# Strassen's seven products for the down projection of two of the four hidden parts, in one run of 26 pairs a layer

**Profiler page.** How to read it: one execution, slowest core, us unless ns; L and a number is a source line. 1 busy time by engine, 2 the same in 40 slices (tenths; PEclk the granted TensorE clock), 3 DMA queues, 4 the chain that set the end, 5 groups by cost and what they waited for, 6 DMA issues and landing times.

```text
span 2325.0 us, 37973 instructions
## 1 busy us (share of the span) xinstructions
PE 2313.3 (99%) x14360; PEld 2078.9 (89%) x14360; DVE 1737.7 (75%) x2847; ACT 1131.9 (49%) x1944; POOL 308.1 (13%) x305
## 2 busy tenths in 40 slices
PE   9999999999999999999999999999999999999998
PEld 7889988999988889999988899998889998899997
DVE  8667668876965679687777897696756776978693
ACT  6268744544543335454533454454326783454453
POOL 2211140000030120000123000003320114000003
PEclk9999999999999999999999999999999999999999
DMA  4820013333323233333233333332470003223332
GB/s 160 220 64 2 1 56 100 114 96 102 114 84 102 89 108 100 99 109 110 78 97 100 99 111 100 95 116 84 123 209 28 1 2 98 89 93 102 98 101 84
DMA packets 69295, 217.38 MB, mean 93 GB/s; under 512 B 8193, under 2 KB 8321, under 8 KB 69121
## 3 DMA queue, kind: packets, MB, share of 16 engines
q1 hardware_dynamic: 62928, 204.39, 27.7%
q0 software_dynamic: 5184, 8.40, 1.8%
q10 hardware_dynamic: 1008, 2.21, 0.3%
HBM read 204.48 MB, written 2.10 MB: 89 GB/s over the span
## 4 chain that ended last, share of the span: by engine, by line
PE 77%; DVE 0%; ACT 0%; issue 0%; DVEq 0%; ACTq 0%
PE bank L1901 76%; PE bank L2241 2%; PE bank L2271 0%; DVE branch L1666 0%; DVE big L1894 0%; ACT L695 0%; DVE w_lo L1245 0%; ACT w_hi L737 0%; ACT xg L1108 0%; DVE act_t L1398 0%; DVE x L1208 0%; DVEq L255 0%; DVE rden L1661 0%; DVE rden L1663 0%; PE bank L2145 0%
## 5 line engine op out<-in xcount | busy, mean ns | idle before, releaser
L679 ACT ACTIVATE w_hi<-raw 128x1024 fp32r<-128x1024 f32 (+4 forms) x260 | 239.6, 922 | 297.0 <-DMA raw<-stream 238.3
L1141 DVE TENSOR_TENSOR w_lo<-raw,w_hi 128x1024 fp32r<-128x1024 f32 (+4 forms) x257 | 287.9, 1126 | 112.8 <-ACT w_hi L679 112.4
L1901 PE MATMUL bank<-hid_hi,w_hi 128*128 128x512 f32 x720 | 280.9, 390 | 0.0
L1901 PE MATMUL bank<-hid_lo,w_hi 128*128 128x512 f32 x720 | 280.5, 390 | 0.0
L1901 PE MATMUL bank<-hid_hi,w_lo 128*128 128x512 f32 x720 | 280.3, 389 | 0.0
L1901 PE MATMUL bank<-xs_hi,w_hi 128*128 128x512 f32 (+2 forms) x720 | 279.2, 388 | 0.8 <-DVE w_lo L1141 0.5
L1901 PE MATMUL bank<-xs_lo,w_hi 128*128 128x512 f32 (+2 forms) x720 | 273.4, 380 | 0.0
L1901 PE MATMUL bank<-xs_hi,w_lo 128*128 128x512 f32 (+1 forms) x704 | 267.5, 380 | 0.0
L1208 DVE TENSOR_TENSOR x<-bank,x 128x512 f32<-128x512 f32 (+1 forms) x160 | 110.2, 689 | 198.7 <-PE bank L1901 198.3
L1901 PE MATMUL bank<-mix_hi,w_hi 128*128 128x256 f32 (+1 forms) x768 | 246.0, 320 | 0.0
L1901 PE MATMUL bank<-mix_hi,w_lo 128*128 128x256 f32 (+1 forms) x768 | 244.8, 319 | 0.0
(11 more groups left out here) (280 smaller groups left out, 5878.8 us busy)
## 6 DMA issues: line engine op xcount, KB each, us to landing
raw<-stream SPq DMA_DIRECT2D x131, 512.0 KB, 3.7
raw_b<-pairs SPq DMA_DIRECT2D x80, 512.0 KB, 4.8
raw_a<-pairs SPq DMA_DIRECT2D x64, 512.0 KB, 4.6
raw<-stream SPq DMA_DIRECT2D x32, 448.0 KB, 3.4
raw<-stream SPq DMA_DIRECT2D x32, 384.0 KB, 3.1
raw<-stream SPq DMA_DIRECT2D x32, 320.0 KB, 2.9
w_f<-stream SPq DMA_DIRECT2D x18, 512.0 KB, 3.7
raw<-stream SPq DMA_DIRECT2D x34, 256.0 KB, 2.6
```

What stands on the lines that cost most here:

```text
L679: nc.scalar.activation(w_hi[:, slot, 0:n], raw[:, k, 0:n], ACT.Copy).then_inc(w_hi_ready, 1)
L1141: nc.vector.tensor_tensor(w_lo[:, slot, 0:n], raw[:, k, 0:n], f32(w_hi[:, slot, 0:n]), ALU.subtract).then_inc(w_lo_ready, counted(b))
L1901: return nc.tensor.matmul(out_, w, v, start=start, stop=stop, skip_group_check=onto)
```

**Old kernel.**

| what | value |
|---|---|
| median of three runs | 2326.59 us |
| the profiled execution's own time | 2326.84 us |
| its span | 2325.0 us |
| PE (TensorE matmul) busy | 2313.3 us, 99% of the span |
| PEld (weight load) busy | 2078.9 us, 89% |
| DVE (VectorE) busy | 1737.7 us, 75% |
| ACT (ScalarE) busy | 1131.9 us, 49% |
| POOL (GpSimd) busy | 308.1 us, 13% |
| granted TensorE clock, mean | 0.999 |
| bytes by DMA, mean rate | 217.38 MB, 93 GB/s |

**Task.**

```python
def swiglu(h, w_gate_up, w_down):
    g, u = jnp.split(h @ w_gate_up, 2, axis=-1)
    return (jax.nn.silu(g) * u) @ w_down
# in each of the DEPTH = 4 layers
x = x + m
x = x + swiglu(rmsnorm(x, ffn_norm[i]), ffn_w_gate_up[i], ffn_w_down[i])
```

**Change tried.** The parts become 4, 6, 6 and 6 tiles. In the two middle parts the down projection is done in pairs as well: a pair is two output tiles of 128 channels against the six hidden tiles of its part, seven products of three half-width tiles, 63 matmuls of 256 tokens in place of 36 of 512. A layer is now one run of 26 pairs (6 up, 4 down, 6 up, 4 down, 6 up), followed by 8 plain down blocks. For the down pairs VectorE also makes the sums of the hidden operand (ht32), ScalarE and VectorE split them, and the results go into the residual x in quarters. The pairs' weights lie in the four ring slots alone; each slot is refilled for the next pair once the last product that reads it is done (RELEASED). The sums s1 and s3 of the weights come from DMAs on GpSimd's queue that add onto loaded data. The first down pair of a part runs its products in another order (FIRST_DOWN) and waits for its operands tile by tile. The weights of the last part's plain down blocks are loaded after the last pair's chunks have been split.

The diff, cut to its core (of the removed lines only the first ones are shown):

```diff
-PARTS = (4, 5, 6, 7)
-TILES_AT = (0, 4, 9, 15)
+PARTS = (4, 6, 6, 6)
+TILES_AT = (0, 4, 10, 16)
 LAST_PART = len(PARTS) - 1
 FIRST_TILES = PARTS[0]
-PAIRS = (0, 5, 6, 7)
-PAIRS_AT = (0, 0, 5, 11)
-LAYER_PAIRS = sum(PAIRS)
+SEQ = [(kind, p, j) for p in range(1, LAST_PART + 1) for kind, n in (("up", PARTS[p]), ("down", MT // 2 * (p < LAST_PART)))
+       for j in range(n)]
...
+FIRST_DOWN = ("s1", "a11", "s2", "s4", "s3", "a12", "a22")
+WEIGHT_AT = {"s1": (0, 0), "s2": (1, 0), "s4": (1, 1), "a11": (2, 0), "a12": (2, 1), "a22": (3, 0), "s3": (3, 1)}
+RELEASED = (1, 4, 6, 7)
...
+                for r in range(2, LAYER_PAIRS):
+                    load_s1(l, r)
+                    load_pair(l, r)
+                sp.wait_ge(sw_lo_ready, 4 * LAYER_PAIRS * (l + 1))
+                at = plan.down_block(l, LAST_PART) + MT
+                loads(at - MT, at)
...
+                    gp.wait_ge(s1_full[r % 2], loaded(q))
+                    gp.dma_start(s1_of(r), pairs[q, :, 2 * w:3 * w], accum_op=ALU.add).then_inc(s1_sum[r % 2], 16)
+                    gp.wait_ge(other_half[r % 2], loaded(q))
+                    gp.dma_start(pair_raw(r)[:, BW + w:BW + 2 * w], pairs[q, :, 0:w], accum_op=ALU.add
+                                 ).then_inc(s3_sum[r % 2], 16)
...
+                    act.wait_ge(product_done, 7 * (q - 1) + RELEASED[c])
+                nc.scalar.activation(chunk(l, r, c)[0], chunk_from(r, c), ACT.Copy).then_inc(sw_hi_ready, 1)
...
+                    pair_high(l, r, 3)
+                    if was:
+                        operand_high(*was[1:])
+                    if r == 0:
+                        act.wait_ge(hid_full, HIDDEN_TILES * l + FIRST_TILES)
+                    snap(r, first)
+                    if ahead:
+                        pair_high(l, r + 1, 0)
+                    else:
+                        down_high(l, 0)
+                    snap(r, second)
+                    if was:
+                        last_high(*was[1:])
+                    snap(r, third)
+                    if ahead:
+                        pair_high(l, r + 1, 1)
+                    else:
+                        down_high(l, 1)
+                    if kind == "up":
+                        t0 = HIDDEN_TILES * l + TILES_AT[p]
                         act.wait_ge(c12_ready, q + 1)
...
+                        act.wait_ge(hid_lo_ready, t0 + j - (1 if j else 0))
+                        wait_past(act, ht_ready, 4 * (k_pair(l, p, j // 2) if p < LAST_PART else K_PAIRS * (l + 1)))
+                        nc.scalar.activation(acts[j % 2][:, H:2 * H], lin[:, 0, :], ACT.Silu).then_inc(half_silu, 1)
+                    snap(r, fourth)
+                    if kind == "up":
+                        act.wait_ge(product_done, 7 * q + done(r, "a12"))
+                        nc.scalar.activation(acts[j % 2][:, 0:H], bank[4][:, 0:H], ACT.Silu).then_inc(half_silu, 1)
+                    if ahead:
+                        pair_high(l, r + 1, 2)
...
+                nc.vector.tensor_tensor(s2, s1, a11, ALU.add).then_inc(s_ready, 1)
+                dve.wait_ge(s_ready, 2 * q + 1)
+                nc.vector.tensor_tensor(s4, a12, s2, ALU.add).then_inc(s_ready, 1)
...
+                    if j % 2 == 0:
+                        nc.vector.tensor_tensor(ht32[:, i, 0, :], b11, b12, ALU.subtract).then_inc(ht_ready, 1)
+                        return
+                    nc.vector.tensor_tensor(ht32[:, i, 2, :], b22, b12, ALU.subtract).then_inc(ht_ready, 1)
+                    dve.wait_ge(ht_ready, 4 * g + 2)
+                    nc.vector.scalar_tensor_tensor(out=ht32[:, i, 1, :], in0=ht32[:, i, 2, :], scalar=-1.0, in1=b11,
+                                                   op0=ALU.mult, op1=ALU.subtract).then_inc(ht_ready, 1)
...
+                    if was[0] == "up" and was[1] < LAST_PART and was[2] % 2:
+                        token_low(*was[1:], 2, 4, 3)
+                    if ahead:
+                        pair_sums(l, r + 1)
+                    dve.wait_ge(snapped, 4 * q + 3)
+                    wait_past(dve, half_silu, 2 * of_kind("up", q))
+                    wait_past(dve, d_step, 2 * nth_down)
+                    if r == 0:
+                        dve.wait_ge(hid_lo_ready, HIDDEN_TILES * l + FIRST_TILES)
+                    nc.vector.tensor_tensor(lin[:, 0:3:2, :], part_sums[:, 1:3, :],
+                                            part_sums[:, 0:1, :].broadcast_to([P, 2, H]), ALU.add
+                                            ).then_inc(sums_ready, 1)
...
+                    for k in range(kt):
+                        if kind == "down" and j == 0:
+                            wait_hidden(l, p, name, k)
+                        cols = slice(at * w + k * P, at * w + (k + 1) * P)
+                        end = mm3(dst[name][:, 0:H], (hi[:, cols], lo[:, cols]),
+                                  token_part(name, k) if kind == "up" else hidden_part(name, k),
+                                  opens and k == 0, k == kt - 1, not opens)
...
+                for r in range(LAYER_PAIRS):
+                    pair(l, r)
+                down, t0 = plan.down_block(l, LAST_PART), HIDDEN_TILES * l + TILES_AT[LAST_PART]
+                for b in range(down, down + MT):
+                    project(b, b % RING, PARTS[LAST_PART], hid, (hid_lo_ready, t0) if b == down else None)
```

More of the change, by code:

```diff
@@ L40 @@
 HIDDEN_TILES = 22
-PARTS = (4, 5, 6, 7)
-TILES_AT = (0, 4, 9, 15)
+PARTS = (4, 6, 6, 6)
+TILES_AT = (0, 4, 10, 16)
 LAST_PART = len(PARTS) - 1
 FIRST_TILES = PARTS[0]
-PAIRS = (0, 5, 6, 7)
-PAIRS_AT = (0, 0, 5, 11)
-LAYER_PAIRS = sum(PAIRS)
+SEQ = [(kind, p, j) for p in range(1, LAST_PART + 1) for kind, n in (("up", PARTS[p]), ("down", MT // 2 * (p < LAST_PART)))
+       for j in range(n)]
+LAYER_PAIRS = len(SEQ)
+UPS = sum(1 for s in SEQ if s[0] == "up")
+DOWNS = LAYER_PAIRS - UPS
+K_PAIRS = sum(PARTS[1:LAST_PART]) // 2
 H = 256
@@ L141, in width, with of_kind, k_pair, order_of @@
             p, k = divmod(b - at - 2 * FIRST_TILES, MT)
-            if 0 <= p <= LAST_PART:
-                return PARTS[p] * P
+            if p in (0, 1):
+                return PARTS[p * LAST_PART] * P
         return BW
     def down_block(self, l, p):
-        return self.ffn[l] + 2 * FIRST_TILES + MT * p
+        return self.ffn[l] + 2 * FIRST_TILES + (MT if p else 0)
     def norm_blocks(self, n):
         return self.out_block(n // 2) if n % 2 else self.down_block(n // 2 - 1, LAST_PART)
[L158 to L168, removed]
+def width(r):
+    return P * (MT // 2 if SEQ[r][0] == "up" else PARTS[SEQ[r][1]] // 2)
+def of_kind(kind, q):
     l, r = divmod(q, LAYER_PAIRS)
-    buf = [j % 2 for n in PAIRS for j in range(n)]
-    return l * buf.count(buf[r]) + buf[:r].count(buf[r])
-FIRST_CHUNKS = {5: (0, 1), 6: (2,), 7: (3,)}
+    return l * (UPS if kind == "up" else DOWNS) + sum(1 for s in SEQ[:r] if s[0] == kind)
+def k_pair(l, p, i):
+    return K_PAIRS * l + sum(PARTS[1:p]) // 2 + i
+FIRST_CHUNKS = {4: (0,), 5: (1,), 6: (2,)}
 PRODUCTS = ("s1", "s2", "a11", "s4", "s3", "a12", "a22")
-S1_DONE, S2_DONE, A11_DONE, S4_DONE, S3_DONE, A12_DONE, A22_DONE = range(1, 8)
-WEIGHT_AT = {"s3": (0, 0), "s1": (0, 512), "s2": (1, 0), "s4": (1, 512), "a11": (2, 0), "a12": (2, 512), "a22": (3, 0)}
+FIRST_DOWN = ("s1", "a11", "s2", "s4", "s3", "a12", "a22")
+WEIGHT_AT = {"s1": (0, 0), "s2": (1, 0), "s4": (1, 1), "a11": (2, 0), "a12": (2, 1), "a22": (3, 0), "s3": (3, 1)}
+RELEASED = (1, 4, 6, 7)
+def order_of(r):
+    return FIRST_DOWN if SEQ[r][0] == "down" and SEQ[r][2] == 0 else PRODUCTS
+def done(r, name):
+    return order_of(r).index(name) + 1
+def snaps(r):
+    return [n for n in order_of(r) if n in ("s1", "s2", "a11", "s3")]
 ITEMS = GROUPS * TT
@@ L360, in build, with hid_11 @@
                   xs_lo[:, MT - 1, :].rearrange("p (k t) -> p k t", k=2)]
+        ht_hi, ht_lo = (t[:, 0:6, :].rearrange("p (i k) (h t) -> p i (k h) t", i=3, h=2) for t in (xs_hi, xs_lo))
+        def hid_11(t, i):
+            return t[:, 3 + i // 2, bass.ts(i % 2, H)]
         def f32(ap):
@@ L432, in build, with pair_raw, chunk, s1_of @@
             "sums_ready", "c12_ready", "c22_ready", "c21_ready", "half_silu"))
[L434 to L456, removed]
+        def pair_raw(r):
+            return raw_a if r % 2 else raw_b
+        def chunk(l, r, c):
+            slot, n = (plan.ffn[l] + c) % RING, width(r) * (1 if c == 0 else 2)
+            return w_hi[:, slot, 0:n], w_lo[:, slot, 0:n]
+        def s1_of(r):
+            return s32[:, (r % 2) * S:(r % 2) * S + width(r)]
+        def chunk_from(r, c):
+            w = width(r)
+            if c == 0:
+                return s1_of(r)
+            return s32[:, BW:BW + 2 * w] if c == 1 else pair_raw(r)[:, BW * (c - 2):BW * (c - 2) + 2 * w]
+        def loaded(q):
+            return 16 * (q // 2 + 1)
+        def pairs_from(l):
+            return plan.down_block(l, 0) + MT
         s_end = (plan.blocks - 1) % RING
```

(188 more changed lines are left out.)

294 lines of the change are left out of this document (144 added, 150 removed).

**Predicted.** The prediction took TensorE to bound these stages, with added work on VectorE and ScalarE making it wait. Terms of -19 + 16 + 16 + 4 gave +17 us; it took 2341 us, since waits partly hide each other, range 2311 to 2366.

**After the run.** The kernel now needs 2.1% more time.

The changed kernel takes 2374.56 us (median of four runs, 2373.65 to 2375.48) against 2326.57 us before: 1.0207 of the time before, with a 95% interval from 1.0189 to 1.0224. It is 48 us slower, and lies above the range that was forecast.

A forecast was written before the change was run, and what follows sets the result against it.

The forecast's parts named there:

- TensorE's gain: In 32 down pairs, 63 half-width matmuls replace two down blocks: 0.60 us saved a pair, 19.2 us in all.
- The pairs after an odd tile: In 16 up pairs, second silu and last snap reach the seventh product late: about 1 us each, 16 us.
- The steps from up to down pairs: At 8 steps the last tile's sums, splits and snaps don't fit behind 1.08 us products: about 2 us each, 16 us.
- The last part's weights: Last part's down weights load late, with ScalarE blocked behind them: about 1 us in each of 4 layers.
- The rival: Small operations keep up, only the 8 up-to-down steps cost 0.5 us each: 2312 us; chance of faster 0.30.

The follow-up runs named there:

- both moves: Changed kernel with the last part's first two down weight blocks loaded early and the fourth snap directly behind the third: 2338.15 us, 1.0052 of before.
- both snaps first: Changed kernel with the early load, the fourth snap directly behind the third, and s1's snap ahead of the last tile's high parts: 2329.46 us, 1.0016 of before.

**Why the prediction was right in direction and too small in size.**

**The main cause.** The change is 48 us slower because the down pairs need sums and splits of the hidden operand, most of which VectorE and ScalarE do after every odd hidden tile, while TensorE depends on both several times in each pair. With the work after odd tiles left out (and one late load moved, worth 14.2 us) the kernel took 2309.4 us, 51.0 us less than with that load moved alone, and 16.2 us less than the kernel before. Together the two account for 65 of the 67.7 us by which TensorE's matmuls came late.

**TensorE's gain: right.** The forecast was 0.60 us for each of 32 down pairs, 63 half-width matmuls of 120 ns in place of 36 of 227, or 19.2 us. In the trace after, the undisturbed matmuls of down pairs start every 0.12 us, and in all seven kernels (the change and six variants) the measured difference to before is the sum of TensorE's gaps less 19.2 us, within about 1 us. In the stretches of pairs that were looked at the granted clock was 1.00. The Trainium skill ("TensorE: Matmul & The Clock Gate", section Back-to-back issue gap) gives an isolated gap of 262 cycles for 256 columns, an estimate of 109 ns at 2.4 GHz; the trace has 120 ns for these float32r matmuls, each with its weight load. By the page's cycles for both widths, 262 and 518, the gain would be an estimated 0.9 us a pair in place of 0.60; the measurement decides.

**The pairs after an odd tile: right place, half the size.** The forecast put a wait before the seventh product of 16 up pairs and called it "about 1 us", 16 us; it was 1.94 us, 31.4 us in all. This is the term that failed, with half of the missing 31.5 us. It isn't worked out in the forecast; beside it stand VectorE's whole program (10.9 us) against TensorE's whole pair (10.08 us), 0.8 us more, and a start about 1 us late. But the product waits for a point inside the program. In one such pair (times on the trace's axis), ScalarE saw the pair before end at 554.15. VectorE started 1.0 us later and worked 8.4 us to the sum that the silu needs, and the silu, the snap (ScalarE's copy of a partial result out of PSUM) and the way to TensorE took 0.9 us more: the product began 10.25 us after 554.15, where 8.4 us would have been in time. VectorE's durations and its late start were as forecast; they weren't added up along this path.

**The queue's order: the missed part.** The forecast had the silu and the last snap reach the seventh product late. But that snap needed nothing from VectorE; it stood in ScalarE's program behind a copy and a silu that did. Moving this one line took off 23.6 us. The Trainium skill ("Perfetto Trace Analysis", section Tensor Engine Instruction) says that "ACT/DVE/GPSIMD are strict FIFO", and the runs agree: ScalarE idled until 562.50 ahead of the copy, though the product whose snap stood behind it (s3) had issued its last matmul at 560.97, 1.6 us before the seventh product was due (562.53). With a second snap moved as well, and the late load, the kernel took 2329.5 us, 0.16% above before: order on ScalarE and one load were 44 of the 48 us. What stays, 22 us of gaps against 19 us of gain, is mostly at the step from up to down pairs, where TensorE waits for VectorE's low parts; whether it is the amount of VectorE's work or its order was not tested.

**The steps from up to down pairs: right.** Forecast were 2 us at each of 8, 16 us; the trace has 2.26 us, 18.1 us.

**The last part's weights: right mechanism, too small by three.** Forecast was 1 us in each of four layers; the gap is 3.2 us, 13.0 us in all, and moving the load gave 14.2 us. The load can be issued only after the last pair's last split, and about 3.4 us pass until ScalarE's copy; with ScalarE blocked, TensorE waited 2.3 to 2.6 us of that in each layer. The rest, 3.0 us, is the clock.

**The clock: not in the forecast.** Three times, right after a wait of 2.0 to 2.4 us, the granted clock of TensorE was 0.5 for 3.4 us, and the half-width matmuls started every 0.213 us in place of 0.12. This cost 4.5 us, which the sums here hold: 3.0 at the last part's weights, 1.3 in another pair and 0.2 after an odd tile.

**The sum.** The forecast's terms made +17 us and its time was set at +14, "since the waits are estimates and partly hide each other". They didn't hide each other: with measured sizes the terms are -19.2 + 31.4 + 18.1 + 13.0 + 5.2 = 48.5 us, where the 5.2 us, mostly in the first up pairs of a part, had no term in the forecast, and the gains of the two moves added up to within 1.4 us. The rival, 2312 us because the small operations keep up, did not come true: a time near it, 2309 us, was reached only with a part of the computation left out.

**DMA was no cause.** Traffic rose from 217 to 293 MB. With both weight sums by DMA left out the kernel took 2370.0 us, 1.0189 of before against the change's 1.0207, with overlapping intervals; and the kernel that took 2309.4 us moved the same 293 MB as the change, with 3.2 us of gaps in all.

**What to carry to other kernels.**

When a change gives the bottleneck engine less work and its helpers more, compare deadlines and not totals: for each point at which the bottleneck waits, add up the helpers' path to that point, late start, queue neighbours and latencies included. In an in-order queue, an operation that frees the bottleneck (a snap out of PSUM) should stand ahead of every one that waits for a busier engine; here two moved lines and one earlier load won back 44 of 48 us. Waits at different places of the bottleneck's program added up here, so don't discount them for overlap without a row that shows it.

**What the runs showed of the hardware.**

DMAs that add onto SBUF took, from issue to landing (median), 7.2 us for 256 KB into s, where the plain load of the same size took 4.6 us; but the 256 KB sums into raw_b and raw_a took 5.1 and 4.1 us, so what adding itself costs isn't shown. They were hidden: with them left out TensorE's gaps fell only from 67.7 to 63.4 us. In a stretch of pairs with the DMA engines 78% busy at 181 GB/s, VectorE's operations still took 0.69 us for 512 columns and 1.22 for 1024, as in the kernel before, whose mean was 93 GB/s. TensorE's spacing of 0.12 us at 256 tokens was the same in up and down pairs, with operands from different tiles.

TensorE's mean granted clock over the kernel was 0.997 (0.999 before), but the mean hides three drops in stretches of pairs. The clock was 0.5 for 3.4 us each time, and matmuls of 256 tokens started every 0.213 us. Each drop came within 1.2 us after a wait of 2.0 to 2.4 us. Not every wait brought one: the trace has 20 waits of 1.86 us or more, and those of 2.44 and 2.60 us brought none. The kernels with fewer or shorter waits (both moves; no work after odd tiles; both snaps first) had no such drop between their first and last pair.
